# A transformer kernel whose SBUF buffers are placed in another order

### Which function is being tuned?

```python
def reference(...):
    x = first_block(x, mem, ...)     # hybrid_mixer, memory_attention, swiglu
    return second_block(x, c_2, ...) # band attention + mLSTM, then PEER

def peer_ffn(h, w_pq, sub_keys, u_exp, v_exp):
    def block(xb):
        q = (xb @ w_pq).reshape(PEER_BLOCK, PEER_HEADS, 2, D_KEY // 2)
        s = jnp.einsum("thpd,hpnd->thpn", q, sub_keys)
        s_top, i_top = lax.top_k(s, PEER_TOPK)
        cand = (s_top[:, :, 0, :, None] + s_top[:, :, 1, None, :]).reshape(...)
        best, ci = lax.top_k(cand, PEER_TOPK)
        ...
        e = i1 * N_KEYS + i2
        gate = jax.nn.softmax(best, axis=-1)
        u = u_exp[e]
        v = v_exp[e]
        act = jax.nn.gelu(jnp.einsum("thkd,td->thk", u, xb))
        return jnp.einsum("thk,thkd->td", gate * act, v)
```

### What was edited?

The order in which the buffers are allocated changes, and with it the address of each. `ring` and `xT` come first, then `weight_split` and `hT` (with `h_split` on it), then the small buffers, and `arena` comes last. Ahead of `arena` a filler of 32 bytes is put in where its start would not be a multiple of 64. The first free byte of a partition, rounded up as the allocator does it, is 16512, so the starts are:

| buffer | bytes in a partition | start before | start after |
|---|---|---|---|
| `weight_split` | 16384 | 16512 | 49280 |
| `hT` / `h_split` | 32768 | 32896 | 65664 |
| `arena` | 113600 | 65664 | 115456 |
| `ring` | 16384 | 179264 | 16512 |
| `xT` | 16384 | 195648 | 32896 |
| `small` and the rest | 16992 | 212032 | 98432 |

```diff
+        ring = sb("ring", [P, RING, D])
+        xT = sb("xT", [P, KD, T])
         w_split = sb("weight_split", [P, 2, 2, D], F32R)
         h_base = nc.sbuf_base + -nc.sbuf_base % 32
         hT = sb("hT", [P, 2 * KD, T])
-        arena_base = nc.sbuf_base + -nc.sbuf_base % 32
-        assert arena_base % 64 == 0
-        arena = sb("arena", [P, ARENA])
-        ring = sb("ring", [P, RING, D])
-        xT = sb("xT", [P, KD, T])
         small = sb("small", [P, N_SMALL])
         const = sb("const", [P, N_CONST])
         sq = sb("sq", [P, 2, T])
...
         tiny = sb("tiny", [P, 1])
         rcol = sb("rcol", [P, NT])
+
+        if (nc.sbuf_base + -nc.sbuf_base % 32) % 64:
+            sb("up_to_a_line", [P, 8])
+        arena_base = nc.sbuf_base + -nc.sbuf_base % 32
+        assert arena_base % 64 == 0
+        arena = sb("arena", [P, ARENA])
```

### Where does the old version spend its time?

How to read it: one execution, slowest core, us unless ns; L and a number is a source line. 1 busy time by engine, 2 the same in 40 slices (tenths; PEclk the granted TensorE clock), 3 DMA queues, 4 the chain that set the end, 5 groups by cost and what they waited for, 6 DMA issues and landing times.

```text
span 2565.6 us, 33209 instructions
## 1 busy us (share of the span) xinstructions
PE 2493.4 (97%) x12623; PEld 2093.4 (82%) x12623; DVE 1665.9 (65%) x2564; ACT 971.2 (38%) x1571; POOL 1294.5 (50%) x667
## 2 busy tenths in 40 slices
PE   9999988999999999999999999999999999999997
PEld 6877765787786777688689999999999888888886
DVE  2246354776501814432369896999864699999995
ACT  3256555222223343633333333344433333333333
POOL 3540331444454333144434787555578666676771
PEclk9999999999999999999999999999999999999999
DMA  5320121655523221022222788898999999999992
GB/s 215 134 74 1 60 72 33 208 195 179 165 99 115 74 91 58 26 91 98 90 83 97 266 299 296 277 305 294 297 350 380 325 367 363 358 370 366 363 355 78
DMA packets 213310, 511.04 MB, mean 199 GB/s; under 512 B 18464, under 2 KB 101408, under 8 KB 212768
## 3 DMA queue, kind: packets, MB, share of 16 engines
q1 hardware_dynamic: 124272, 340.32, 38.2%
q0 software_dynamic: 36864, 134.23, 14.7%
q10 hardware_dynamic: 52016, 34.37, 4.3%
HBM read 456.41 MB, written 52.43 MB: 198 GB/s over the span
## 4 chain that ended last, share of the span: by engine, by line
PE 82%; DVE 5%; POOL 5%; ACT 3%; DMA 2%; issue 2%; SPq 0%; DVEq 0%; ACTq 0%
PE bank L2001 67%; PE bank L2493 3%; POOL weight_split L771 3%; PE bank L2100 3%; PE bank_and L2001 2%; DMA ring<-weights 2%; POOL weight_split L790 1%; PE bank_and L1971 1%; ACT weight_split L908 1%; PE bank L2090 1%; PE bank L1982 1%; PE bank_and L2076 1%; PE bank L2076 1%; POOL arena L801 1%; DVE h_split L1377 1%
## 5 line engine op out<-in xcount | busy, mean ns | idle before, releaser
L2001 PE MATMUL bank<-h_split,weight_split 128*128 128x384 f32 (+1 forms) x5640 | 1162.1, 363 | 33.1 <-DVE h_split L1377 9.7
L2001 PEld LDWEIGHTS bank<-h_split,weight_split 128*128 128x128 f32 x5640 | 1006.5, 188 | 166.2 <-issue 27.4
L771 POOL TENSOR_TENSOR weight_split<-ring,weight_split 128x1024 fp32r<-128x1024 f32 x185 | 462.6, 2501 | 804.1 <-ACT weight_split L908 804.1
L2001 PE MATMUL bank<-late_weight_split,weighted_split 128*128 128x512 f32 x2268 | 514.3, 389 | 0.0
L2001 PEld LDWEIGHTS bank<-late_weight_split,weighted_split 128*128 128x128 f32 x2268 | 425.7, 188 | 88.4
L801 POOL DMA_INDIRECT arena<-weights,arena x256 | 318.1, 1242 | 211.6 <-DVE arena L1758 124.0
L790 POOL TENSOR_TENSOR weight_split<-ring,weight_split 128x1024 fp32r<-128x1024 f32 x129 | 310.3, 2406 | 66.5 <-ACT weight_split L1242 64.0
L908 ACT ACTIVATE weight_split<-ring 128x1024 fp32r<-128x1024 f32 x185 | 194.9, 1054 | 279.1 <-PE bank L2001 244.3
L1242 ACT ACTIVATE weight_split<-ring 128x1024 fp32r<-128x1024 f32 x130 | 137.6, 1060 | 401.1 <-PE bank L2001 304.1
L1899 DVE TENSOR_TENSOR arena<-arena 128x384 f32<-128x384 f32 x128 | 226.5, 1770 | 4.0 <-DMA arena<-expert_acts 3.6
L1758 DVE CUSTOM_DVE_ANT_0 arena<-arena,bank_and 128x1024 f32<-128x1024 f32 x128 | 155.2, 1216 | 73.3 <-DMA arena<-weights,arena 66.8
(11 more groups left out here) (351 smaller groups left out, 2808.4 us busy)
## 6 DMA issues: line engine op xcount, KB each, us to landing
ring<-weights SPq DMA_DIRECT2D x497, 512.0 KB
expert_acts<-arena SPq DMA_DIRECT2D x128, 192.0 KB
gates_spread<-arena ACTq DMA_DIRECT2D x24, 1024.0 KB
arena<-gates_spread SPq DMA_DIRECT2D x96, 256.0 KB
arena<-expert_acts SPq DMA_DIRECT2D x128, 192.0 KB
arena<-weights,arena POOLq DMA_INDIRECT x256
arena<-bias_sel ACTq DMA_DIRECT2D x1, 2048.0 KB, 7.7
arena<-bias_band ACTq DMA_DIRECT2D x1, 2048.0 KB, 8.0
```

The lines of the kernel that those rows point to most:

```text
L771: nc.gpsimd.tensor_tensor(w_split[:, (count - 1) % 2, 1, :], ring[:, n % RING, :], w_split[:, (count - 1) % 2, 0, :], ALU.subtract).then_i ...
L2001: ins = mm(*args, start=start, stop=stop)
```

### How long did it take before?

| | |
|---|---|
| median of 3 runs | 2567.78 us (2567.38 to 2571.35) |
| the profiled execution's own time | 2567.38 us |
| its span in the profile | 2565.6 us |
| TensorE busy | 2493.4 us (97%) |
| VectorE busy | 1665.9 us (65%) |
| GpSimd busy | 1294.5 us (50%) |
| ScalarE busy | 971.2 us (38%) |
| mean granted TensorE clock | 0.996 |
| moved by DMA | 511.04 MB, mean 199 GB/s |
| the chain that ended last | TensorE 82%, VectorE 5%, GpSimd 5%, ScalarE 3%, DMA 2% |

### Did it help?

Slower: a run takes 0.73% more time than it did.

The changed kernel took 2587.39 us (median of 4 runs, 2583.95 to 2589.33) against 2567.9 us for the kernel before: ratio 1.0073, 95% interval 1.0058 to 1.0087, 19.5 us more. The profiled execution's span went from 2565.6 to 2585.3 us.

The account below looks back on a forecast made before the run. The prediction took TensorE as the bound before 1880 us and from 2021 to 2542 us, and transfers only from 1893 to 2003 us; 2567.8 - 1.5 = about 2566 us, range 2557 to 2572.

Parts of the forecast that it names:

- what could mind is the DMA traffic: Expert stage: of all engines and transfers, weight tiles landing in `ring` and gathered rows in `arena` could mind the address.
- TensorE's full stretches: Before 1880 us and from 2021 to 2542 us TensorE is full, so cheaper transfers buy nothing there.
- A few per cent off each transfer: Expert stage, 1893 to 2003 us: slightly cheaper transfers save 1 to 2 us, giving about 2566 us.
- the rival of cheaper packets: Expert stage: packets some 6% cheaper at better starts return nearly 10 us, 2558 us; chance 0.33 together with any other gain.
- transfers set the pace from 1893 to 2003 us: Only there, with DMA share 1.01 and about 24 experts, do transfers set the pace; they can give back 10 us at most.
- VectorE reads `arena` 6% slower: Last stage: slower `arena` reads make VectorE 529 us long, the time about 2576 us; slower in all has chance 0.17.

### Why was the prediction wrong?

**The cause.** The change moved `arena` from 128 past a multiple of 256 bytes to a multiple of 256, while `weight_split` and `hT` stayed at 128 past one. Every matmul with one operand in `arena` and one in those buffers then had its operands 128 bytes further apart modulo 256, and in the last stage, where the two had been a multiple of 256 apart, a matmul of 512 columns started every 232.4 ns instead of 226.7. That is measured from both sides: 128 bytes more ahead of `arena` in the changed kernel gave 2568.42 us (ratio to the kernel before 0.9995, 0.9984 to 1.0007), and 128 bytes ahead of `arena` in the kernel before gave 2589.11 us (1.0084, 1.0067 to 1.0100). Moving all three buffers to multiples of 256 gave 2567.52 us, so the distance counts and not an operand's own start; setting `hT` 128 bytes apart from the other two slowed also the matmuls on it, 227.3 to 232.8 ns, and gave 2604.32 us.

**The sum of the 19.7 us of span.** The last stage: 533.02 - 520.08 = 12.9 us. The SwiGLU down projection, from its first matmul's start to its last one's: 126.4 - 124.3 = 2.1 us, by these two lines on its tile (duration ns min/median/max, first and last start), before and then after:

```profile
L2001 PE MATMUL bank<-hidden_layer_split,weight_split x528: 387/389/499, 689.7 to 814.0; 128*128 128x512 f32 x176
```

```profile
L2004 PE MATMUL bank<-hidden_layer_split,weight_split x528: 387/393/505, 689.1 to 815.5; 128*128 128x512 f32 x176
```

The branch stage: 121.23 - 119.96 = 1.3 us. The pairs that went from 64 to 192 apart and back nearly cancel (192 x 3.6 ns against 192 x 3.2 ns). That is 16.3 us. Most of the rest shows in TensorE's granted clock, in two windows of each kernel (length, busy times, PEclk, DMA share, GB/s), before and then after:

```profile
1600.00:1650.00 50.00, 46.98 (x313) 46.58 (x312) 49.97 (x46) 17.97 (x31) 26.18 (x17) 1.00 0.86 274
940.00:970.00 30.00, 29.66 (x135) 21.93 (x133) 7.91 (x30) 11.05 (x22) 8.42 (x4) 1.00 0.16 53
```

```profile
1600.00:1650.00 50.00, 46.98 (x298) 46.54 (x297) 48.72 (x50) 18.95 (x30) 27.76 (x18) 0.97 0.78 259
940.00:970.00 30.00, 30.00 (x129) 21.85 (x128) 7.34 (x29) 9.65 (x21) 7.29 (x3) 0.94 0.16 54
```

For 3.4 us near 947 us and again near 1616 us the granted clock was 1.2 instead of 2.4 GHz: 0.03 x 50 + 0.06 x 30 = 3.3 us. TensorE had been busy for 79.0 of the 79 us ahead of the first drop and for 78.9 of the 82 us ahead of the second; in the kernel before it was busy for 78.7 of 79 and 78.7 of 81 us at the same places, and no drop came. The drop near 947 us is also in the traces of the changed kernel with `arena` moved by 128 bytes and of the one with all three buffers at multiples of 256, which took no longer than the kernel before, so it isn't of the slow distance. The second one stands in the profiles of all three kernels with a slow last stage (near 1616, 1617 and 1629 us) and in none of the three with a fast one; whether the slower matmuls bring it on stays open.

That makes 19.6 of 19.7 us, and smaller shifts cancel. The kernel after is 0.6 us ahead when the SwiGLU down projection starts; it loses 1.4 us between 1445 and 1615 us, where its chain has two `ring` loads that the chain of the kernel before does not have, and gets 0.7 us back by the start of the last stage:

```profile
1459.74 7.46 DMA ring<-weights
...
1523.15 6.75 DMA ring<-weights
```

**"The question is whether any engine or transfer minds the address; what could mind is the DMA traffic."** The first half was the right question, the second the step that failed. The forecast took TensorE's full stretches, 520.4 of 521 us in the last stage, as proof that nothing could move there. So the cost of a matmul, which it held fixed without a reason, was the missing term: 12.9 us in the last stage alone. Where one engine is full, every nanosecond per instruction counts in whole. TensorE's own reads were never asked about, though it reads two operands at addresses that the change moves against each other.

**"A few per cent off each transfer would be worth 1 to 2 us."** No gain of that kind is to be seen. `ring` went from 64 past a multiple of 128 to a multiple, the gathered rows from 128 past a multiple of 256 to a multiple. The median packet of 4096 bytes took 159 ns on both queues, before and after and in the four kernels named above. Most packets take just that, so the mean says more: on the queue that loads `ring` it was 190.2 ns before and 185.1 after, but 184.9 in the kernel with `hT` moved, whose `ring` starts at 64 past a multiple of 256 as before; on the queue of the gathers it was 182.7 before and 185.6 after. The Trainium skill, DMA: Bandwidth & Descriptors, "How a descriptor splits into AXI transactions", says that the first transaction of a descriptor that does not start on a 256-byte boundary starts at the boundary below. For 4096 bytes that makes 17 transactions instead of 16, an estimate from that section. Of these two only the gathered rows came onto such a boundary, and they got no cheaper; `ring` lies off one in both kernels (64 past before, 128 past after). So the rival of cheaper packets, 2558 us, had nothing behind it, and its sum was off as well: 6% of the 110 us is 6.6 us and gives 2561 us.

That transfers set the pace from 1893 to 2003 us was read rightly: the stretch kept its share (1.01 and 1.00) and its 117 to 118 us of busy TensorE. ScalarE's waits for `ring` loads between 1395 and 2025 us did grow, from 33.7 to 56.1 us. They were 49.0 to 56.1 us in the three kernels of the new order and 33.7 to 42.0 in the three of the old, in one profile each; two of the new order took 2568.42 and 2567.52 us, so the time shows no cost of it.

**"VectorE reads `arena` 6% slower: 2576 us."** The way to slower was looked for on the wrong engine. VectorE's strided multiply got shorter, 1770 to 1443 ns in the mean, and its busy time in the last stage fell from 499.4 to 471.8 us. ScalarE, which waited for that multiply before, waits for TensorE now; these lines of the waits (us in total, times, longest), before and then after, show the turn:

```profile
ACT weighted_split L1276 <- DVE arena L1899: 263.2, 120, 4.1
...
ACT late_weight_split L1242 <- PE bank L2001: 42.5, 50, 2.6
```

```profile
ACT late_weight_split L1245 <- PE bank L2004: 280.7, 116, 2.7
...
ACT weighted_split L1279 <- DVE arena L1902: 44.3, 34, 3.5
```

All this is off the path, since TensorE's idle time in the stage is 0.0 in both kernels.

**The range and the chances.** 2557 to 2572 us allowed 4 us on the slow side, with a chance of 0.17 for slower. The prices in it came from terms that were thought of; a change of every address touches every read of the kernel, and the range should have held a slow-down of the engine that is on the path.

### What carries over to other kernels?

Where a hot float32 matmul has 512 or 384 columns, place its two operands so that their starts are a multiple of 256 bytes apart in the partition, and assert that in the code: 64 bytes apart cost 1%, 128 or 192 apart 2.5 to 3% of each matmul of 512 columns, 128 apart 1.3% at 384 columns, and one filler of 128 bytes decides between 2568 and 2588 us. Measure other widths: at 408 columns 128 bytes apart was 1.4% the faster, 182.3 against 184.9 ns. Where a change moves addresses, look first at the engine that is on the path and compare its spacing from start to start for each pair of operands: the page shows busy TensorE in both cases, and a mean of 395 instead of 389 ns is all that stands out. Where a profile shows an engine full, count that as exposure, not as safety.

### What did the runs show of the hardware that was not expected?

- Spacing of matmuls of 512 float32 columns by the distance of their operands modulo 256 bytes, over six kernels and nine pairs (one, `memory_out_split` with `weight_split`, has only 24 to 34 neighbours in each kernel, and both ends of the range at 192 are its own): 226.6 to 228.1 ns at 0, 229.1 to 230.2 at 64, 232.4 to 233.6 at 128, 232.8 to 234.3 at 192. At 384 columns 173.5 at 0 and 175.8 at 128. Not only the mean moves: in the last stage of the kernel before, at distance 0, the spacing is 226 or 227 ns for all but 4 of 2267, and in the kernel after, at 128, it runs from 228 to 241 ns.
- The rule is measured for 384 and 512 columns only. At 408 columns (1632 bytes) the order turns round: 184.9 ns at 0 in five kernels, 182.3 at 128 in the one with `hT` moved. At 256 columns, met only at 64 and 192 apart and with 96 matmuls in a kernel, the means go from 113.3 to 117.8 ns in no order of distance.
- The dependence on the distance suggests that the reading of the next weights meets the reading of the moving operand, but no run took one of the two away, so this is argued and not shown. The Trainium skill, SBUF — State Buffer, "A bandwidth-pool intuition that's wrong (but worth ruling out)", gives TensorE a second, independent read port for weight loads. With two wholly independent reads one would expect no effect of their distance, and here it costs 2.5%; the measurement decides on the cost, and what brings it about stays open.
- The start of a buffer made no difference to DMA that can be seen: 159 ns for the median packet of 4096 bytes with `ring` at 64, 128 and 192 and the gathered rows at 0 and 128 modulo 256. The mean on the queue that loads `ring` went from 184.9 to 190.2 ns over the six kernels, and in both of these extremes `ring` starts at 64.
- In the three kernels with the slow last stage VectorE's strided multiply took 1426 to 1462 ns in the mean, in the three with the fast one 1770 to 1792. Its median hardly differs (924 before, 942 after). What changes is the long ones: over 1500 ns are 61 of 128 before, with a mean of 2736 ns, and 52 after, with a mean of 2201 ns. What makes them long, perhaps how they meet GpSimd's work, no run isolates.
